# A mixture of experts: where the single experts stand in the order, and when the second sum is added

**Trace summary.** How to read it: one execution, slowest core, us unless ns; L and a number is a source line. 1 busy time by engine, 2 the same in 40 slices (tenths; PEclk the granted TensorE clock), 3 DMA queues, 4 the chain that set the end, 5 groups by cost and what they waited for, 6 DMA issues and landing times.

```text
span 1306.6 us, 20480 instructions
## 1 busy us (share of the span) xinstructions
PE 1149.2 (88%) x7232; PEld 570.3 (44%) x7232; DVE 500.7 (38%) x1411; ACT 265.7 (20%) x592; POOL 250.2 (19%) x295
## 2 busy tenths in 40 slices
PE   3999999977778787999989999998988899898991
PEld 1687775324443334545445444433333333333440
DVE  2356376033453333144753333332332323322326
ACT  2132343122333133113011111111111111111110
POOL 0200000142423230000012122222231231222211
PEclk9999999988888797999999999998998999998996
DMA  9979999999998896999989999999999999999955
GB/s 370 421 293 327 337 359 355 348 352 348 370 387 329 318 395 256 380 316 323 362 320 330 304 384 380 393 385 399 393 393 399 395 401 389 394 394 386 345 137 153
DMA packets 91642, 457.89 MB, mean 350 GB/s; under 512 B 14841, under 2 KB 15385, under 8 KB 74769
## 3 DMA queue, kind: packets, MB, share of 16 engines
q1 hardware_dynamic: 59552, 347.80, 68.8%
q0 software_dynamic: 27712, 81.48, 19.9%
q10 hardware_dynamic: 4272, 27.27, 6.4%
HBM read 432.51 MB, written 104.15 MB: 411 GB/s over the span
## 4 chain that ended last, share of the span: by engine, by line
PE 73%; DMA 9%; DVE 7%; issue 5%; SPq 4%; ACT 1%; POOLq 0%; DVEq 0%
PE banks L762 24%; PE banks L786 12%; PE banks L1781 7%; PE banks L595 4%; PE banks L1771 4%; PE banks L749 3%; DMA reg_q<-in_w_gate_up 2%; PE banks L737 2%; PE banks L1948 2%; PE banks L657 2%; DVE reg_s L2037 2%; SPq L1606 2%; DMA reg_w<-in_cache_v 2%; SPq L1607 2%; DMA reg_q<-in_cache_k 1%
## 5 line engine op out<-in xcount | busy, mean ns | idle before, releaser
L762 PE MATMUL banks<-reg_q,reg_w 128*32 128x512 f32 (+2 forms) x768 | 205.7, 595 | 3.2 <-DVE reg_w L1186 2.3
L786 PE MATMUL banks<-reg_q,reg_w 128*32 128x512 f32 (+2 forms) x532 | 136.9, 624 | 5.6 <-issue 5.1
L1532 POOL DMA_INDIRECT routed_sum<-reg_w,sidx x74 | 107.5, 1452 | 160.9 <-DVE reg_w L1224 61.2
L762 PEld LDWEIGHTS banks<-reg_q,reg_w 128*32 128x32 f32 (+2 forms) x768 | 70.8, 138 | 119.0 <-issue 117.4
L1180 DVE SCALAR_TENSOR_TENSOR reg_w<-banks,small,reg_w 128x256 f32<-128x256 f32 x45 | 21.8, 484 | 261.2 <-ACT reg_w L1375 261.2
L762 PE MATMUL banks<-spare,reg_w 128*32 128x512 f32 (+2 forms) x320 | 108.4, 640 | 10.4 <-issue 10.4
L1528 POOL DMA_INDIRECT reg_w<-h_rows,gidx x45 | 47.2, 1050 | 353.9 <-DVE gidx L1141 327.6
L762 PE MATMUL banks<-hT,reg_w 128*32 128x512 f32 (+2 forms) x304 | 85.3, 675 | 17.3 <-issue 17.3
L1375 ACT ACTIVATE reg_w<-banks 128x256 f32<-128x256 f32 x45 | 17.3, 384 | 405.6 <-PE banks L762 405.6
L762 PE MATMUL banks<-reg_s,reg_w 128*32 128x512 f32 x432 | 93.8, 599 | 0.0
L1781 PE MATMUL banks<-hT,reg_q 128*128 128x260 f32 x384 | 88.2, 389 | 3.9 <-DVE spare L2003 2.3
(11 more groups left out here) (380 smaller groups left out, 1611.0 us busy)
## 6 DMA issues: line engine op xcount, KB each, us to landing
reg_q<-in_w_gate_up SPq DMA_DIRECT2D x33, 2048.0 KB, 36.4
reg_q<-in_w_down SPq DMA_DIRECT2D x33, 1024.0 KB
out_win_k_s<-in_win_k SPq DMA_DIRECT2D x8, 4094.0 KB
out_win_v_s<-in_win_v ACTq DMA_DIRECT2D x6, 4094.0 KB
reg_w<-in_w_ada SPq DMA_DIRECT2D x11, 2048.0 KB, 14.7
hT<-in_w_gate_up SPq DMA_DIRECT2D x11, 2048.0 KB
spare<-in_w_gate_up SPq DMA_DIRECT2D x10, 2048.0 KB
reg_s<-in_w_gate_up SPq DMA_DIRECT2D x10, 2048.0 KB
```

The costliest lines, as they stand in the source:

```text
L762: last = mm(pb[j % 2][of, :], lhsT=xT[:, j % 2, k, of], rhs=wgu[LOAD[p] % NBUF][:, k, :], start=(k == 0), stop=(k == KC - 1))
L786: last = mm(pb[6 + hh][of, :], lhsT=aT[:, j % 2, c, of], rhs=down_w(LOAD[p] % NBUF, c, hh), start=(c == 0), stop=(c == 1))
L1532: nc.gpsimd.indirect_dma_start(rsum[n], bass.IndirectOffsetOnAxis(ap=idx[0:of.stop - of.start, :], axis=0), y[of, u, :], None, bounds_chec ...
```

**Old kernel.**

| what | value |
|---|---|
| median of three runs | 1304.86 us (1304.31 to 1307.73) |
| the profiled execution | 1308.37 us, span 1306.6 us |
| TensorE matmul busy | 1149.2 us (88%) |
| VectorE, ScalarE, GpSimd busy | 500.7, 265.7, 250.2 us |
| DMA moved | 457.89 MB, mean 350 GB/s |
| last matmul of the last unit ends | 1279.07 us |
| last scatter issued, landed | 1282.73, 1288.46 us |

**Reference program.**

```python
def _moe(h, w_router, e_bias, w_gate, w_up, w_down, ws_gate, ws_up, ws_down):
    ...   # 8 experts for each row, and their weights in the sum: gates
    a = jax.nn.silu(jnp.einsum('td,edf->tef', xt, w_gate)) * jnp.einsum('td,edf->tef', xt, w_up)
    return jnp.einsum('tef,efd->td', a * gt[..., None], w_down)
    ...
    return (routed + shared).reshape(shp)

    x = x + gt2 * _moe(h2, w_router, e_bias, w_gate, w_up, w_down, ws_gate, ws_up, ws_down)
```

**Modification.** The constant that says how many single experts stand at the end goes from 4 to 1; the other three are dealt out among the pairs and trios, as those before them were. The units are still 45 and the scatters 74. The end of the order, with the experts' position in the order of loading, was single (60), single (61), single (62), single (63), and is now pair (58, 59), trio (60, 61), trio (62, 61), single (63). Scatters alternate between the sums to the end, the last one going into sum 0. VectorE adds sum 1 behind its work for the last unit, instead of in three parts behind the last three. The transfer that loads sum 1 waits, as before, for all of that sum's scatters; the wait for its buffer is put another way.

```diff
-LATE = 4
+LATE = 1
...
 def into(n):
 
-    return n % 2 if n < NSENT - LATE else 0
+    return (NSENT - 1 - n) % 2
...
                 dve.wait_ge(y_ready, 2 * j + 2)
                 V.tensor_copy(y[:, u, 512:1024], pb[7][:, :]).then_inc(yB_set, 1)
-                if j >= NU - LATE + 1:
-                    for t in ((0, 1), (2, 3), (4,))[j - (NU - LATE + 1)]:
+                if j == NU - 1:
+                    for t in range(TT):
                         add_sum(t, 1)
...
-            sp.wait_ge(y_ready, 2 * (NU - LATE) + 2)
+            sp.wait_ge(y_ready, 2 * UNIT[LOADS[max(range(0, NE, NBUF))]] + 2)
             sp.wait_ge(scattered[1], 16 * (ZEROS + added(1, NSENT)))
```

**Estimate beforehand.** The prediction took the expert phase from about 750 us to be bound by the weights' transfers. From 1305 us it took off 18 for TensorE's earlier end and added 11 for the late sum: 1298 us, 1287 to 1310 in 8 of 10 cases.

**Outcome.** Run time went up by 0.53%.

The changed kernel takes 1311.0 us (median of 20 runs, 1305.82 to 1317.42), the kernel before 1304.59 us (20 runs beside them): the ratio is 1.0053, with a 95% interval of 1.0039 to 1.0067. The change makes the kernel slower by 5 to 9 us. The profiled execution has a span of 1309.3 us against 1306.6.

What follows compares the result with a forecast made beforehand.

Steps and rivals of the forecast that it cites:

- the middle waits for the weights: Expert phase from about 750 us: bound by the transfers that bring in the weights, with TensorE losing time in jumps.
- some 45 us of loss: Expert phase before the change: TensorE's time lost in jumps between units, not all of which would come back.
- TensorE would end 18 us earlier: End of TensorE's work: weights in near 1240 us, some 16 us of TensorE behind them; end at 1261 instead of 1279.
- the late sum costs 11 us: Behind TensorE's end: sum 1 is landed, loaded and added before sum 0 is loaded and added, 11 us more than before.
- its 38.5: From TensorE's end to the end of the kernel: some 38.5 us after the change, against 27.5 us before.
- The landing: End of the kernel: the last scatter into sum 1 has to land, 5.7 us, before its rows are loaded.
- alternating to the end saves almost nothing at the last scatter: Last scatter: it still waits for the one before it in its own sum, so alternating the sums saves almost nothing.
- The way to the other side: Middle: pair and trio bursts outrun six weight buffers, only 5 us of waiting go, 11 us tail makes 1311; slower 0.17.

**Why the prediction was wrong.**

The prediction said 1298 us, 18 us gained in the middle and 11 lost at the end. Measured were 1311.0 us against 1304.59, a ratio of 1.0053 (1.0039 to 1.0067). In the traces 4.0 us are gained from the first SiLU to the last (the activation that follows a unit's gate and up matmuls), and 9.0 are lost behind it. The main cause of the slower time is the sum that is now added late: with the new treatment of the sums alone, in the old order of units, the kernel took 1314.81 us against 1306.69 (ratio 1.0067, 1.0044 to 1.0091), and with the new order alone, the last four scatters kept in one sum, it took 1306.06 us (ratio 0.9998, 0.9976 to 1.0021).

**That the middle waits for the weights: right in the main.** When three quarters of the down weights were not loaded, every wait for weights vanished, the granted clock stayed at 1.00 between 900 and 1150 us, where it had fallen to 0.92 or 0.93 in some stretches of 50 us, and the stretch from the first to the last SiLU fell from 594.75 to 546.5 us in the old order and from 590.73 to 547.4 us in the new one. The prediction counted some 45 us of loss before the change; the difference is 48.3 us. It put the start of this at about 750 us: the DMA engines are full from there on, but TensorE first stood still at 901.3 us. Between 850 and 1100 us the 16 DMA engines have a share of 1.02 to 1.03 with 388 to 398 GB/s, before and after. The Trainium skill, page "HBM Reference", section "Specifications (TRN2)", says that one core streaming alone gets about 425 GB/s and is held there by its 16 DMA engines. The traces lie below that figure, with gathers and adding scatters mixed in.

**That TensorE would end 18 us earlier, because the weights are in near 1240 us and the last expert needs 16 us of TensorE behind them: this is the step that failed.** TensorE ended 4 us earlier, counted from the first SiLU. (Besides, 1240 and 16 make 1256 us, and the prediction took 1261.) The step looked at the last expert alone. The wait that counts is the last one in which TensorE stands still, and in the changed kernel it stands ahead of the first unit of a trio (two units that share three experts). It ends at 1231.2 us, and behind it come three units, that one among them: 41.7 us of TensorE to 1272.9, not 16. Before, the last wait ended at 1201.9, with six units and 77.1 us behind it. So 35.4 us less work stands behind the last wait, but that wait ends 31.5 us later, counted from the first SiLU: it is for the expert at place 61 of the loading order, in place of 58, and the stream delivers one expert every 9.5 us in either order (20 units with 31 experts took 293.5 us between two waits before; after, 4 units with 6 experts take 56.8 us on average). Three experts at this pace are 28.4 of the 31.5 us; the other 3.1 stay unexplained. Of 35.4 and 31.5 us a gain of 4 remains.

Four units of the new order take 50.4 us when nothing waits, so with 56.8 us of weights for them the new order still loses 6.4 us in every four units: it spreads the same shortage evenly and does not end it. All of the waiting cost 48.3 us before and 43.3 after, and the order with pairs and trios at the end has 0.9 us more work for TensorE.

**That the late sum costs 11 us: right in kind, 9.0 us in size.** The prediction's terms add up to 37.1 us behind TensorE's end and not to its 38.5; measured were 36.4 us, against 27.5 before. The landing was counted with 5.7 us, but this scatter was issued 1.2 us ahead of TensorE's end and landed 2.7 us behind it; the 2.2 us from the last addition to the end of the span were not among the terms. Sum 1, one of the two that the scatters add into, now has its last scatter in the last unit but one. It lands at 1275.6 us, the load brings the first rows 3.6 us later, five tiles are added in 12 us, and only then does the load of sum 0 begin, at 1291.3 us, although its own last scatter was issued at 1275.4. The program makes that load wait for the additions of sum 1, and for the last 6.5 us it waited for nothing else. Its first rows took 3.8 us, so an estimate from these rows is that up to 3.8 of the 9.0 us come from this wait and not from the late sum as such; no run tried the load without it. The Trainium skill, page "DMA: Bandwidth & Descriptors", section "Anatomy of one DMA — SWDGE (gpsimd) path", has a transfer issued by GpSimd cost about 2.0 us plus its bytes at 436 GB/s, which for a tile of 512 KB is estimated at 3.2 us. The loads here, which SyncE issues, brought their first tile in 3.6 and 3.8 us. That the late place of the additions in the program is not the cost in itself was shown with the last four scatters in sum 0: the additions stood at the same place, ran from 1271.3 to 1283.4 us while the last scatters landed, and the end came 5.4 us sooner behind the last SiLU than in the changed kernel.

**That alternating to the end saves almost nothing at the last scatter: right.** It was issued 12.4 us behind the last SiLU before and 11.4 us after. It still waits for the scatter before it in its own sum, and the time of this link is not what the end waits for any more.

**The way to the other side.** The prediction named it: the bursts of a pair (a unit of two experts) and a trio outrun the six buffers, only 5 us of the waiting go, and the time is 1311 us. What the waiting cost did shrink by 5.0 us and the time was 1311.0 us. That the times agree so closely is in part luck: 5 gained and 11 lost make 6 us, and the traces have 4.0 and 9.0. The mechanism was not quite this one either: the average of four units already asks for 56.8 us of weights in 50.4 us of work, with no burst needed. It was written down as the less likely case, since the period of the new order, six experts in four units, was not set beside the pace of the weights that the jumps already showed.

Still open: the traces add up to 5.0 us of loss and the ratio to 6.9 us, 5.1 to 8.7; single profiles don't settle that difference.

**What to carry to other kernels.**

When a stream of weights bounds a stage, spreading light work into it gains only what is left behind the last wait: find the pace of the stream from the distance between two waits, set it beside the work of one period, and count the units behind the last wait, not behind the last transfer. Work that is hidden behind the last units, such as a partial sum that is finished early, pays for its place: before those units are moved, look at what was done in their shadow. Two accumulators let scatters overlap, but at the end the one that finishes last should have nothing queued ahead of its load.

**What the runs showed of the hardware.**

A wait for weights cost more than its own length. In the windows of the changed kernel around its last wait (PE, PEld, DVE, ACT, POOL busy us with counts, granted clock, DMA share, GB/s) the granted clock falls and comes back only later:

```profile
1221.00:1226.00 5.00, 5.00 (x23) 2.72 (x23) 1.80 (x8) 1.90 (x4) 1.05 (x1) 1.00 1.02 363
1226.00:1231.00 5.00, 0.03 (x1) 0.00 (x0) 0.69 (x1) 0.00 (x0) 1.57 (x1) 0.75 1.00 418
1231.00:1236.00 5.00, 4.79 (x28) 1.39 (x32) 0.00 (x0) 0.00 (x0) 0.00 (x0) 0.57 0.96 344
1236.00:1241.00 5.00, 5.00 (x47) 1.86 (x40) 0.24 (x1) 0.66 (x2) 0.00 (x0) 1.00 0.57 214
```

TensorE stood still for 5.2 us; in the 5 us behind that the mean granted clock was 0.57, so it ran for most of them at 1.2 and not at 2.4 GHz, and the 64 gate and up matmuls took 9.07 us where the next unit's took 7.00. Behind the six waits of the changed kernel these matmuls took 8.53 to 9.81 us, 12.65 us more in all than at 7.00 each. With the 30.7 us of waiting that makes 43.4 us; leaving out three quarters of the down weights gave back 43.3 between the first and the last SiLU. The start of the expert phase also moved more than thought: the first SiLU lay between 670.6 and 681.4 us in six profiles of kernels that differ little up to there, and that range is wider than the whole effect of the change; these profiles don't show why.
